# Modulation row blocks two and three of a decoder layer: summed on VectorE, with one product of ones per block

### What does this kernel compute?

```python
c_act = jax.nn.silu(c)
mod = c_act @ w_ada + b_ada                     # (1, 1024) @ (1024, 6144)
shift1, scale1, gate1, shift2, scale2, gate2 = jnp.split(mod[:, None, :], 6, axis=-1)
h = rms_norm(x, g_norm_mix) * (1 + scale1) + shift1
proj = h @ w_in                                 # (512, 3072)
# q, k normalised per head, partly rotated; dilated attention and stick-breaking attention
x = x + gate1 * (merged @ w_out)
h2 = rms_norm(x, g_norm_ffn) * (1 + scale2) + shift2
x = x + gate2 * hierarchical_moe(h2, ...)       # 32 experts, top 2 of one group
```

### Which lines change?

For blocks two and three VectorE forms the sum over the eight pieces itself in float32: the first piece times its column of `c_act`, each further one multiplied and added to the sum (`ada_piece`). One product of ones per block then sums the 128 partitions on TensorE (`ada_total`, four matmuls). Pieces 0 to 9 alternate between two load slots, the others use the first. VectorE does the pieces at the end of the units named in `ADA_AFTER`; the two products stand after units 8 and 17, and `mod_round` before VectorE's part of units 9 and 18 (before: 8 and 16). The load of the third bias moves from ScalarE's queue to SyncE's. Two sums lie where queries, keys and values are stored later, so three waits are added on ScalarE.

```diff
+        ada_slots = [ada_slot, arena[:, base + 1024:base + 3072]]
+        ada_sum = [arena[:, base + 4096:base + 6144], arena[:, base + 8192:base + 10240]]
+        TWO_SLOTS = 10
+        def ada_place(n):
+            return n % 2 if n < TWO_SLOTS else 0
 # SyncE
+            def load_ada(n):
+                if n == 1:
+                    sp.wait_ge(ada_used, KC)
+                if n >= 2:
+                    sp.wait_ge(ada_acc, n - 1 if n <= TWO_SLOTS else n)
+                lo = 2048 * (1 + n // KC)
+                sp.dma_start(ada_slots[ada_place(n)], ada_rows[:, n % KC, lo:lo + 2048]
+                             ).then_inc(ada2_in[ada_place(n)], 16)
...
-            for n in range(1, 2 * KC):
-                sp.wait_ge(ada_used, KC + n)
-                sp.dma_start(ada_slot, ada_rows[:, n % KC, lo:lo + 2048]).then_inc(ada2_in, 16)
...
+            load_ada(13)
+            sp.wait_ge(mod_out, 16)
+            sp.wait_ge(gates_kept, 1)
+            load_bias(sp, 2)
+            for n in range(14, 2 * KC):
+                load_ada(n)
 # GpSimd
-            pool.wait_ge(ada_used, 3 * KC)
+            pool.wait_ge(ada_acc, 2 * KC)
 # TensorE
-            def ada(lhs_k, rhs, first, last):
+            def ada_total(r):
+                pe.wait_ge(mod_rows, 4 + r)
+                pe.wait_ge(ada_acc, KC * (r + 1))
                 for j in range(4):
-                    mm = pe.matmul(ps[32 * j:32 * j + 32, 7, :], crep[:, lhs_k, :], rhs[:, j * CH:(j + 1) * CH],
-                                   start=first, stop=last, tile_position=(0, 32 * j))
+                    mm = pe.matmul(ps[32 * j:32 * j + 32, 7, :], one[:, 0:32], ada_sum[r][:, j * CH:(j + 1) * CH],
+                                   start=True, stop=True, tile_position=(0, 32 * j))
                 mm.then_inc(ada_used, 1)
...
-            ada_more(0)
...
-                if u <= 2 * KC:
-                    ada_more(u - 1)
+                if u in (KC, 2 * KC + 1):
+                    ada_total(u // KC - 1)
 # ScalarE
+                    if t == 0 and ch == C_QRES:
+                        act.wait_ge(ada_acc, TWO_SLOTS)
+                    if t == 0 and ch == C_KRES:
+                        act.wait_ge(ada_used, KC + 1)
...
+                    if t == 0:
+                        act.wait_ge(ada_used, KC + 2)
...
-                if u == KC + 2:
-                    act.wait_ge(mod_out, 16)
-                    act.wait_ge(gates_kept, 1)
-                    load_bias(2)
 # VectorE
-                dve.wait_ge(ada_used, KC * (r + 1))
+                dve.wait_ge(ada_used, KC + r)
...
+            ADA_AFTER = {1: (0, 1), 2: (2,), 3: (3, 4), 4: (5, 6), 5: (7,), 6: (8,), 7: (9, 10), 8: (11,),
+                         11: (12,), 12: (13,), 15: (14,), 16: (15,)}
+            def ada_piece(n):
+                r, k = divmod(n, KC)
+                dve.wait_ge(ada2_in[ada_place(n)], ada_load(n))
+                w, total, c_k = ada_slots[ada_place(n)], ada_sum[r], crep[:, k, 0:1]
+                if k == 0:
+                    ins = dve.tensor_scalar(total, w, c_k, None, ALU.mult)
+                else:
+                    ins = dve.scalar_tensor_tensor(out=total, in0=w, scalar=c_k, in1=total, op0=ALU.mult, op1=ALU.add)
+                ins.then_inc(ada_acc, 1)
+                dve.wait_ge(ada_acc, n + 1)
...
-                if u in (KC, 2 * KC):
+                if u in (KC + 1, 2 * KC + 2):
                     mod_round(u // KC)
...
                 if t in (1, 2):
                     split_lo(ch + 1, t - 1)
+                for i in ADA_AFTER.get(u, ()):
+                    ada_piece(i)
```

More of the change, by code:

```diff
@@ L183, in hybrid_layer, with ada_load @@
         gate1b = arena[:, 5 * SLOT_W + 2 * KC * P:5 * SLOT_W + 2 * KC * P + D]
+        ada_slots = [ada_slot, arena[:, base + 1024:base + 3072]]
[3 more added lines that the diff above has]
+            return n % 2 if n < TWO_SLOTS else 0
+        def ada_load(n):
+            return 16 * sum(ada_place(i) == ada_place(n) for i in range(n + 1))
         def ada_first(j):
@@ L260, in hybrid_layer @@
         ada_in = [sem(f"ada_in{k}") for k in range(8)]
-        ada2_in = sem("ada2_in")
+        ada2_in = [sem(f"ada2_in{i}") for i in range(2)]
+        ada_acc = sem("ada_acc")
         w_ld = [sem(f"w_ld{j}") for j in range(10)]
@@ L276, in hybrid_layer @@
         cols_ok = sem("cols_ok")
-        trig_arg, trig_ok = sem("trig_arg"), sem("trig_ok")
+        trig_ok = sem("trig_ok")
         ss_ok, var_ok, seed_ok, xn_ok = sem("ss_ok"), sem("var_ok"), sem("seed_ok"), sem("xn_ok")
@@ L382, in more_rounds, with load_bias @@
             return top
+        def load_bias(eng, r):
+            for j in range(4):
+                lo = 2048 * r + CH * j
+                eng.dma_start(modr[32 * j:32 * j + 32, :],
+                              b_ada[0:1, lo:lo + CH].to_broadcast([32, CH])).then_inc(bias_in, 16)
         @block.sync
@@ L407, in _ @@
             sp.wait_ge(hT_ps, KC)
-            sp.dma_start(ada_slot, ada_rows[:, 0, 2048:4096]).then_inc(ada2_in, 16)
+            def load_ada(n):
[6 more added lines that the diff above has]
+                             ).then_inc(ada2_in[ada_place(n)], 16)
+            load_ada(0)
             load_half(1, 0)
             load_half(1, 1)
-            for n in range(1, 2 * KC):
-                sp.wait_ge(ada_used, KC + n)
-                lo = 2048 * (1 + n // KC)
-                sp.dma_start(ada_slot, ada_rows[:, n % KC, lo:lo + 2048]).then_inc(ada2_in, 16)
[L415 to L420, removed]
+            load_ada(1)
+            for half in range(2):
+                load_half(2, half)
+            for n in range(2, 5):
+                load_ada(n)
+            sp.wait_ge(proj_done, NT)
+            load_half(3, 0)
+            load_ada(5)
+            load_half(3, 1)
+            for n in range(6, 10):
+                load_ada(n)
+            sp.wait_ge(proj_done, 2 * NT)
+            for half in range(2):
+                load_half(4, half)
+            for n in range(10, 13):
+                load_ada(n)
+            sp.wait_ge(proj_done, 3 * NT)
+            for half in range(2):
+                load_half(5, half)
+            load_ada(13)
[3 more added lines that the diff above has]
+            for n in range(14, 2 * KC):
+                load_ada(n)
             for j in range(4):
@@ L733, in split_product @@
                 return mm
[L735 to L741, removed]
             pe.wait_ge(whi_ok, 1)
@@ L1264, in _ @@
             act.dma_start(c_in[:], c[0].rearrange("(p k) -> p k", k=KC)).then_inc(c_ld, 16)
[L1265 to L1269, removed]
             for g in range(4):
@@ L1331, in _ @@
             split_hi(0, 1)
-            act.wait_ge(trig_arg, 1)
+            act.wait_ge(r_arg, 1)
             act.activation(cos16[:, :, 0:HALF], cos_arg, ACT.Sin).then_inc(trig_ok, 1)
@@ L1337, in _ @@
             act.wait_ge(first_T, 5)
-            load_bias(1)
+            load_bias(act, 1)
             def store_qk(u):
@@ L1488, in _ @@
             act.activation(rstd_r[:, :, 0], st[:, 24:28], ACT.Copy).then_inc(hi1_ok, 1)
-            act.wait_ge(r_arg, 1)
+            act.wait_ge(r_arg, 2)
             act.activation(rs[:, 0:16], rs[:, 0:16], ACT.Exp).then_inc(r_exp, 1)
-            act.wait_ge(r_arg, 2)
+            act.wait_ge(r_arg, 3)
             act.activation(rs[:, 40:44], rs[:, 40:44], ACT.Exp).then_inc(r_exp, 1)
@@ L1665, in _ @@
             link(dve.tensor_scalar(C, C, pi_in, -pi_in, ALU.min, ALU.max))
-            dve.tensor_scalar(A, A, pi_in, -pi_in, ALU.min, ALU.max).then_inc(trig_arg, 1)
+            dve.tensor_scalar(A, A, pi_in, -pi_in, ALU.min, ALU.max).then_inc(r_arg, 1)
+            ADA_AFTER = {1: (0, 1), 2: (2,), 3: (3, 4), 4: (5, 6), 5: (7,), 6: (8,), 7: (9, 10), 8: (11,),
[10 more added lines that the diff above has]
+                dve.wait_ge(ada_acc, n + 1)
             for u in range(NU):
@@ L1712, in softmax_max @@
                     dve.wait_ge(qk_tr, QK_LAST - QK_FIRST + 1)
-                    dve.wait_ge(ada_used, 3 * KC)
                 if s == 1:
```

### What does the profiler show before the change?

One profiled execution on the slowest core, in us unless ns is written; L12 is line 12 of the kernel. 1 busy time (PEld: TensorE's weight loads), 2 busy tenths in 40 slices (PEclk: granted clock), 3 DMA queues, 4 the chain that ended last, 5 costly groups with the idle time before them and its releaser, 6 DMA issues.

```text
span 946.1 us, 11716 instructions
## 1 busy us (share of the span) xinstructions
PE 886.3 (94%) x4401; PEld 520.3 (55%) x4401; DVE 469.3 (50%) x841; ACT 217.4 (23%) x345; POOL 139.1 (15%) x169
## 2 busy tenths in 40 slices
PE   2899999999989999999999999999999998998987
PEld 2667678988867676588543443444344333333333
DVE  2441555548797877733663443344334434242325
ACT  3432322335334443403100000000000000000330
POOL 2100211304233011612101000000000000000000
PEclk9999999999999999999799999999999999999999
DMA  9977655420323204452789999999999999999996
GB/s 308 352 255 267 234 203 198 179 89 12 112 99 98 89 0 173 164 235 94 312 328 392 421 420 422 420 421 421 421 421 422 421 422 422 421 422 423 422 418 274
DMA packets 67631, 275.05 MB, mean 291 GB/s; under 512 B 8757, under 2 KB 29757, under 8 KB 40453
## 3 DMA queue, kind: packets, MB, share of 16 engines
q1 hardware_dynamic: 61940, 264.41, 70.6%
q0 software_dynamic: 3952, 9.19, 2.6%
q10 hardware_dynamic: 1696, 0.87, 0.3%
HBM read 263.71 MB, written 14.70 MB: 294 GB/s over the span
## 4 chain that ended last, share of the span: by engine, by line
PE 39%; SPq 20%; DMA 3%; DVE 2%; ACT 1%; issue 1%; DVEq 0%
SPq L446 16%; PE ps L1116 12%; PE ps L732 7%; PE ps L1135 6%; PE ps L1092 4%; DMA arena<-in_w_expert_down 3%; SPq L454 3%; PE ps L939 1%; PE ps L931 1%; PE ps L1102 1%; PE ps L895 1%; ACT slot_r L1522 1%; PE ps L1125 1%; PE ps L1016 1%; PE ps L915 1%
## 5 line engine op out<-in xcount | busy, mean ns | idle before, releaser
L1116 PE MATMUL ps<-arena,hT 128*64 128x512 f32 x1024 | 229.1, 596 | 5.4 <-DMA arena<-in_w_expert_up 4.8
L1116 PEld LDWEIGHTS ps<-arena,hT 128*64 128x64 f32 x1024 | 70.2, 137 | 147.1 <-issue 132.6
L1135 PE MATMUL ps<-arena,hT 128*64 128x512 f32 x512 | 116.9, 599 | 11.8 <-DMA arena<-in_w_expert_down 11.8
L2048 DVE TENSOR_SCALAR hT<-hT 128x256 f32<-128x256 f32 x32 | 9.4, 293 | 238.7 <-ACT hT L1507 238.7
L732 PE MATMUL ps<-slot_r,xs_r 128*128 128x512 f32 x320 | 107.3, 408 | 2.4 <-issue 2.4
L732 PE MATMUL ps<-xs_r,slot_r 128*128 128x512 f32 x320 | 101.4, 398 | 3.9 <-DVE hT_r L1621 1.5
L732 PE MATMUL ps<-slot_r,hT_r 128*128 128x512 f32 x224 | 88.8, 396 | 0.0
L732 PEld LDWEIGHTS ps<-slot_r,xs_r 128*128 128x128 f32 x320 | 77.7, 263 | 13.3 <-issue 4.6
L1135 PEld LDWEIGHTS ps<-arena,hT 128*64 128x64 f32 x512 | 34.1, 137 | 73.6 <-issue 58.5
L732 PEld LDWEIGHTS ps<-xs_r,slot_r 128*128 128x128 f32 x320 | 58.1, 188 | 19.3 <-issue 3.1
L1503 ACT ACTIVATE hT<-ps,slot_rstd 128x512 f32<-128x512 f32 x32 | 22.0, 687 | 203.1 <-PE ps L1092 203.1
(11 more groups left out here) (301 smaller groups left out, 1102.6 us busy)
## 6 DMA issues: line engine op xcount, KB each, us to landing
arena<-in_w_expert_gate SPq DMA_DIRECT2D x64, 1024.0 KB, 25.1
arena<-in_w_expert_up SPq DMA_DIRECT2D x64, 1024.0 KB, 26.8
arena<-in_w_expert_down SPq DMA_DIRECT2D x32, 2048.0 KB, 29.6
xn<-in_w_ada SPq DMA_DIRECT2D x16, 1024.0 KB, 4.8
arena<-in_w_in SPq DMA_DIRECT2D x12, 1024.0 KB, 8.4
arena<-in_w_ada SPq DMA_DIRECT2D x8, 1024.0 KB, 12.0
arena<-in_w_branch_gate SPq DMA_DIRECT2D x4, 2048.0 KB, 8.4
xs<-in_x SPq DMA_DIRECT2D x8, 512.0 KB, 8.4
```

The source lines that it names most:

```text
L1116: mm = pe.matmul(ps[64 * h:64 * h + 64, 2, :], xeT[:, xb, k, CAP * j:CAP * (j + 1)], w_gu(b)[:, :, k, 256 * h:256 * h + 256], start=(k == ...
L1135: mm = pe.matmul(ps[64 * h:64 * h + 64, 4, :], hhT[:, f % 2, 64 * (f // 2):64 * (f // 2) + 64], w_dn(b)[:, f, h * CH:(h + 1) * CH], start= ...
```

### How fast was the old version?

| | us |
|---|---|
| median of three runs | 948.05 |
| the three runs | 947.98, 948.05, 951.36 |
| span of the profiled execution, first to last instruction | 946.1 |
| TensorE busy in the span | 886.3 (94%) |
| VectorE busy | 469.3 (50%) |
| ScalarE busy | 217.4 (23%) |
| GpSimd busy | 139.1 (15%) |

### What was predicted before the run?

The prediction took TensorE to set the pace in the projection, with what follows waiting for it. Its sum was 15.4 + 1.8 - 8.5, about 9 us gained, so 939 us, with a range of 931 to 947.

### Did it help?

| | kernel before | changed kernel |
|---|---|---|
| median, us (four runs each) | 948.0 | 962.6 |
| span of the profiled execution | 946.1 | 957.8 |
| TensorE busy | 886.3 | 878.2 |
| VectorE busy | 469.3 | 503.8 |
| attention's first matmul starts | 202.2 | 212.2 |

A forecast was written before the change was run, and what follows sets the result against it.

The forecast's parts named there:

- 15.4 us of TensorE's work removed: Modulation on TensorE: sixteen pieces become two products of the same shape, 14 x 1.1 us saved.
- 1.8 us of a stall removed: Third bias load leaves ScalarE's queue, where it held ScalarE 2.25 us, then the weight split and TensorE 1.81 us.
- That the pieces of the early units fall into idle time: VectorE before unit 8: of its 37 us of added operations, those of early units were to fall into idle time.
- That a stall costs its idle time: TensorE's stalls were summed as 1.8 us removed and 8 to 9 us given back, with no clock term.
- That a piece is worth 1.1 us: Modulation on TensorE: a piece takes 1.06 us; with overlap at its ends, removing it is worth about 1.1 us.
- That all fourteen are saved: Projection: sixteen pieces become two products, so 14 x 1.1 = 15.4 us were counted as removed.
- That what is saved in the projection reaches the end: Attention, gates and expert weight loads wait for TensorE, so projection time saved should reach the end nearly whole.
- The stalls from unit 8 on, 8 to 9 us: VectorE has no slack from unit 8 on; TensorE stalls at units 10, 12, second product, 18 to 20.
- The one put down to GpSimd's trip to memory and back: Stall of about 3 us at unit 10; GpSimd's trip holds the rotation for 7.5 us.
- The one at the second product: Stall of about 1 us on TensorE at the second product of ones.
- Those forecast for units 12 and 18 to 20: TensorE stalls of about 2 us at unit 12 and 3 us around units 18 to 20.
- The way that it could end on the other side: VectorE's order a whole unit behind, chunks waiting some 4 us for weights: 952 us; slower by over 0.5%: chance 0.07.

### Why was the prediction wrong?

The forecast was 939 us, from 15.4 us of TensorE's work removed, 1.8 us of a stall removed, and 8.5 us of new stalls. Measured were 962.6 us against 948.0. (A unit is 24 matmuls of the projection, four units use one chunk of `w_in`, and a piece is one 128 x 2048 tile of the modulation's weights.)

**The main cause.** The change asks VectorE to do eleven of the sixteen pieces before it takes up the norms of unit 8, the first unit of queries and keys. VectorE works in order, with two load slots, and each slot needs a 4.9 us load and a 2.35 us add in turn. Even with the fourth chunk's weight loads moved behind them, only two pieces came in 7.2 to 7.3 us; with those loads between them, as in the changed kernel, two pieces took 8.1 and 8.6 us from issue to use. So weight splits and norms that TensorE needs stood behind pieces still in flight. TensorE stood idle 21.2 us in the projection instead of 2.65, and behind three of the gaps (4.84, 5.20 and 3.05 us) it ran at half its clock for some microseconds (of its busy time 7.3 us were lost to the clock instead of 1.7). Attention, whose first matmul had started at 202.2 us, started at 212.2, and the rest took 745.6 us, as against 743.9. With the adds cut to 16 columns the same kernel took 947.8 us, and with the loads cut to 128 columns 947.4: with either half of the chain taken away, the loss against the kernel before is gone. Gaps of 12.7 and 12.8 us were left in these two and used up what the pieces had saved.

**That the pieces of the early units fall into idle time: the step that failed.** VectorE was idle there by its busy share, and the forecast set the price of these pieces to zero. But their place in VectorE's order and the arrival of their loads count, not the idle sum. The gaps before units 4 and 8 (4.84 and 3.03 us) and the 5.20 us after unit 9, where VectorE had waited 6.09 us for piece 10's load, are 13.1 us that the sum lacked. With pieces 0 and 1 moved behind the split of unit 2, the gap before unit 4 shrank to 1.22 us, and 13.1 us stood before unit 8: 964.6 us, no gain. With the order mended in four places (these two pieces, two places in SyncE's loads, and GpSimd's transfers) the kernel took 953.9 us, still above the kernel before. So the order on VectorE was part of the loss, and the rate at which pieces arrive is the rest.

**That a stall costs its idle time: wrong too.** The sum had no term for the clock. The row of the kernel before was at hand: behind its 1.81 us gap the granted clock fell. With the bias load moved away in the kernel before, the gap went, the clock stayed full, and attention started 2.96 us earlier, for 1.6 us less of gaps. In the changed kernel the clock lost on busy time is 5.6 us more than before.

The Trainium skill (TensorE: Matmul & The Clock Gate, HAM oscillation) describes a kernel whose TensorE waits for a load in every step and then starts each step at the low clock. The trace here agrees behind three gaps (after the 4.84 us one, 5.43 us busy at clock 0.50 from 67 to 73 us) and not behind the 3.03 us one.

**That a piece is worth 1.1 us: right. That all fourteen are saved: wrong.** With 14 of the 16 products left out of the kernel before (bias load moved) and nothing on VectorE, attention started only 9.5 us earlier and the median fell by 9.3 us, not 15.4. The first two pieces stand before unit 3, and units 2 and 3 wait for VectorE's split and ScalarE's copy anyway: unit 3 started at 56.74 us with them and at 56.99 without. Behind it the twelve others gave 10.0 us, with 2.95 us more of gaps, 1.08 us a piece. The same count gives 1.19 us in the kernel with the pieces shared out between the engines, and 1.20 and 1.14 in two kernels with one block on VectorE.

**That what is saved in the projection reaches the end: right, to about 4 us.** From attention's start to the end, all fourteen kernels that were profiled took 744 to 748 us, whether they started it at 190 or at 217 us.

**The stalls from unit 8 on, 8 to 9 us: right in kind, not in place, and partly by luck.** The one put down to GpSimd's trip to memory and back was forecast at 3 us and was 3.05, and it went when GpSimd's two transfers were taken apart. But it stood behind the 5.20 us gap: with that one gone it was 5.28 us, and with the transfers apart and the order of pieces and loads mended as well, 3.24 us were there again. The one at the second product was 1.44. Those forecast for units 12 and 18 to 20, 5 us, were 0.24, 1.57 (at unit 16) and 0.43, and of these the last had been 0.41 in the kernel before.

**The way that it could end on the other side** was named as VectorE falling a whole unit behind, with 952 us. The direction was right, the cause was not only VectorE's own work, and the size lacked early gaps and clock.

The bill against the kernel before, from the start of unit 3 (0.25 us later) to attention: 17.4 us more of gaps, 5.6 of clock, minus twelve pieces at 1.1 us (13.2) is 9.8 us, and 9.7 were measured; with the spread of a piece's price the sum is good to about 1 us. In the forecast's terms: new gaps were 19.2 us and not 8.5, the clock cost 5.6 us and not nothing, and the pieces gave 13.2 us and not 15.4. Of the other 4.6 us of the medians' 14.6, 1.7 are behind attention's start, and 3.0 come from the profiled execution of the changed kernel being the fastest of its four.

Could the idea pay? Yes, with a share of it. With block two on VectorE in units 2 to 7, block three half on VectorE in units without a split and half on TensorE, the fourth chunk's loads behind the pieces' and the bias load on SyncE, the kernel took 939.6 us, 0.991 of the time before (0.989 to 0.994).

### What carries over to other kernels?

Before moving work into an engine's idle time, list, for each moved instruction, what it waits for and what stands behind it in that engine's order: here the data came 4.9 to 8.6 us after issue, two slots allowed one piece per 3.65 us, and the plan asked for eleven in front of a deadline. Put work with a late operand behind work that the bottleneck needs, and split it between engines at the rate at which data arrive. Before counting work taken off the bottleneck as saved, look at what it waits for next: the first two of the pieces removed here only made existing waits longer. Price a new gap on TensorE with the low clock that can follow it, not with its idle time alone.

### What did the runs show of the hardware?

A gap of 1.81 us was followed by a stretch at half clock in the kernel before, and one of 3.03 us in the changed kernel was not (80 to 100 us at 1.00), so the length of a single gap did not tell here whether the clock would fall. One gap shows it best: without the first piece on TensorE, unit 2 starts at about 50 us behind a gap of 1.82 to 1.86 us in twelve of the kernels. In six of them, the changed kernel among them, the clock stayed at full behind it, and unit 3 then stood 0.79 to 1.75 us waiting for ScalarE. In the other six a stretch at half clock followed, which cost 1.7 us of clock, and unit 3 waited at most 0.3 us. It started at 56.8 to 57.8 us in all twelve, so this loss took the place of a wait and did not reach the end.

The first piece, a multiplication by a column, took 1.28 us for 128x2048, where the multiply-add with a second tensor took 2.35. The Trainium skill (VectorE: DVE Perf Modes, Mode 2×_2P) says that an operation with only one tensor as its input can use both read ports for it, and one with a second tensor cannot. The two times, nearly 1 to 2, agree with it; no run here tests the reason.
